# Two gain spreads and the sample's row spread: from DMA to ScalarE and TensorE in a decoder layer

## The diff under test

`gains[2]` (the channel mixer's gain, a second place for it) is copied on ScalarE from `gains[1]`, and not loaded. Tile 0's normed rows are spread by TensorE into `xn_now` in place of three DMAs and a VectorE copy; TensorE does it ahead of the v picks from 216 on, once VectorE is done with picks 0 to 255. Of the last norm's weights, 4 equal rows are loaded, and TensorE and ScalarE spread them to 128 rows behind the fourth query head of the second pass.

```diff
+GAIN_Y_AFTER = HEADS[1][3]
+SAMPLE_ROWS_AT = FIRST[0] - LEAD + 4
...
             jobs.extend((kind, g, c) for kind in ("query", "score") for c in (2 * head, 2 * head + 1))
+            if g and head == GAIN_Y_AFTER:
+                jobs.extend(("gain_y", half) for half in range(2))
...
             sp.wait_ge(att_done, 5)
-            sp.dma_start(gains[2], a["norm_ffn"].broadcast_to([128, D])).then_inc(ld_gain, 16)
...
             load_w(OUT_1 + 4, Q_1 + 4)
-            sp.wait_ge(xs_ready, 1)
-            for s in range(1, 4):
-                sp.dma_start(xs[NS * s:NS * (s + 1), :], xs[0:NS, :]).then_inc(spread_x, 16)
             load_w(Q_1 + 4, Q_1 + 8)
             sp.wait_ge(out_c, 16 * H)
-            sp.dma_start(gain_y, a["norm_final"].broadcast_to([128, D])).then_inc(ld_gain_y, 16)
+            sp.dma_start(gain_y[0:4, :], a["norm_final"].broadcast_to([4, D])).then_inc(ld_gain_y, 16)
             load_w(Q_1 + 8, len(UNITS))
...
+            def sample_rows():
+                pe.wait_ge(u_free, FIRST[0])
+                pe.wait_ge(xs_ready, 1)
+                for half in range(2):
+                    for s in range(4):
+                        ins = pe.matmul(xn_now[NS * s:NS * (s + 1), half * 512:(half + 1) * 512], ident[0:NS, 0:NS],
+                                        xs[0:NS, half * 512:(half + 1) * 512], start=True, stop=True, skip_group_check=True)
+                ins.then_inc(xn_ready, 1)
+
+            def final_gain():
+                pe.wait_ge(ld_gain_y, 16)
+                for half in range(2):
+                    p = job(("gain_y", half))
+                    pe.matmul(p[:, :], sel[:, 0, :], gain_y[0:4, half * 512:(half + 1) * 512], start=True, stop=True).then_inc(pp_full, 1)
...
                     if at == 0:
                         pe.wait_ge(z_ready, part + 1)
+                    if n == SAMPLE_ROWS_AT:
+                        sample_rows()
...
             for head in HEADS[1]:
                 query_head(1, head)
+                if head == GAIN_Y_AFTER:
+                    final_gain()
...
                 if EO[t] == 0:
-                    dve.wait_ge(ld_gain_y, 16)
+                    for half in range(2):
+                        evacuated(dve, ("gain_y", half))
...
-                    else:
-                        dve.wait_ge(spread_x, 48)
-                        dve.tensor_copy(xn_now[:, :], xs).then_inc(xn_ready, 1)
                     dve.wait_ge(xn_ready, EO[t] + 1)
...
-            dve.wait_ge(ld_gain, 48)
+            dve.wait_ge(gain_kept, 1)
             dve.scalar_tensor_tensor(out=xs[0:NS, :], in0=x[0:NS, 0, :], scalar=rstd[0:NS, 1, 0:1],
...
             faded(3)
             keep()
+            act.wait_ge(ld_gain, 32)
+            act.wait_ge(att_done, 5)
+            A(gains[2], gains[1], ACT.Copy).then_inc(gain_kept, 1)
...
             for head in HEADS[1]:
                 query_head(1, head)
+                if head == GAIN_Y_AFTER:
+                    for half in range(2):
+                        filled(act, ("gain_y", half))
+                        A(gain_y[:, half * 512:(half + 1) * 512], bank(("gain_y", half))[:, :], ACT.Copy).then_inc(free(("gain_y", half)), 1)
```

More of the change, by code:

```diff
@@ L447, in build @@
         x_sums, sumsq2, rstd2, xn_ready, xs_ready = sem("x_sums"), sem("sumsq2"), sem("rstd2"), sem("xn_ready"), sem("xs_ready")
-        spread_x = sem("spread_x")
+        gain_kept = sem("gain_kept")
         scores_read, picked, picked_v = sem("scores_read"), sem("picked"), sem("picked_v")
@@ L1228, in dot_product @@
                         dve.wait_ge(rstd2, which + 1)
-                        dve.wait_ge(ld_gain, 16 * (which + 1))
+                        if which == 2:
+                            dve.wait_ge(gain_kept, 1)
+                        else:
+                            dve.wait_ge(ld_gain, 16 * (which + 1))
                         dve.scalar_tensor_tensor(out=xn_now[:, :], in0=x[:, t, :], scalar=rstd[:, 1, t:t + 1], in1=gains[which],
                                                  op0=ALU.mult, op1=ALU.mult).then_inc(xn_ready, 1)
-                    else:
-                        dve.wait_ge(spread_x, 48)
-                        dve.tensor_copy(xn_now[:, :], xs).then_inc(xn_ready, 1)
                     dve.wait_ge(xn_ready, EO[t] + 1)
```

## The program it belongs to

```python
xp = xp + mo                                   # mixer's output
xp = xp + peer_ffn(rmsnorm(xp, norm_ffn[l]), w_query[l], keys1[l], keys2[l], u_experts[l], v_experts[l])
...
y_prompt = rmsnorm(xp, norm_final)
# peer_ffn, for each row xt:
u_sel = u_tab[experts]                         # 128 experts a row
act = gelu(einsum('nd,nhkd->nhk', xt, u_sel))
z = gate * act
return einsum('nhk,nhkd->nd', z, v_tab[experts])
```

## Where the time went without the edit

| | before |
|---|---|
| timed, median of 3 | 1610.63 us (1609.94 to 1611.43) |
| profiled execution: first to last instruction | 1810.9 us |
| PE busy | 1110.1 us (61%) |
| DVE busy | 1030.4 us (57%) |
| ACT busy | 272.6 us (15%) |
| POOL busy | 1084.8 us (60%) |
| moved by DMA | 643.92 MB, mean 356 GB/s |
| of it by the gathers' queue q0 | 570.49 MB, 81.7% of 16 engines |
| mean granted TensorE clock | 0.750 |

### Profiler output for the unedited kernel

How to read it: one execution, slowest core, us unless ns; L and a number is a source line. 1 busy time by engine, 2 the same in 40 slices (tenths; PEclk the granted TensorE clock), 3 DMA queues, 4 the chain that set the end, 5 groups by cost and what they waited for, 6 DMA issues and landing times.

```text
span 1810.9 us, 16579 instructions
## 1 busy us (share of the span) xinstructions
PE 1110.1 (61%) x5557; PEld 544.0 (30%) x5557; DVE 1030.4 (57%) x2682; ACT 272.6 (15%) x656; POOL 1084.8 (60%) x1180
## 2 busy tenths in 40 slices
PE   9977999897778889953333377433333334433355
PEld 8974444365654755620000011100000000000001
DVE  5577756457565684765667865565665444444420
ACT  3422343221210332210000000000000001000000
POOL 5334356555456545666756766666666666666663
PEclk9988999899778879986665578766555566556557
DMA  7887899999998999999989999999999999999997
GB/s 241 327 308 258 324 338 377 365 341 344 402 345 310 366 345 391 411 389 376 382 333 358 390 364 383 366 372 371 366 370 370 367 370 372 380 368 370 370 369 274
DMA packets 178652, 643.92 MB, mean 356 GB/s; under 512 B 21728, under 2 KB 21736, under 8 KB 178440
## 3 DMA queue, kind: packets, MB, share of 16 engines
q0 software_dynamic: 156672, 570.49, 81.7%
q1 hardware_dynamic: 21320, 70.28, 10.8%
q10 hardware_dynamic: 576, 2.10, 0.3%
HBM read 637.24 MB, written 5.16 MB: 355 GB/s over the span
## 4 chain that ended last, share of the span: by engine, by line
PE 32%; DVE 21%; POOL 17%; another core or an unknown queue 14%; issue 12%; DMA 1%; ACT 1%; SPq 0%; DVEq 0%; POOLq 0%; ACTq 0%
PE pp L763 14%; POOL ring L721 8%; DVE ring L1239 6%; PE y L1056 5%; PE pp L773 4%; POOL w_ring L721 2%; POOL act_T L721 2%; DVE w_ring L1239 2%; POOL C_sample L721 2%; PE pp L842 2%; DVE act_T L1239 2%; DVE C_sample L1239 1%; POOL keys_T L721 1%; PE pp L1013 1%
## 5 line engine op out<-in xcount | busy, mean ns | idle before, releaser
L721 POOL DMA_INDIRECT ring<-in_u_experts,expert_idx x316 | 304.5, 964 | 281.1 <-issue 79.0
L721 POOL DMA_INDIRECT ring<-in_v_experts,expert_idx_by_token x342 | 329.3, 963 | 219.9 <-remote 90.5
L1239 DVE SCALAR_TENSOR_TENSOR ring<-ring,x_normed 128x1024 f32<-128x1024 f32 x316 | 372.9, 1215 | 134.3 <-DMA ring<-in_u_experts,expert_idx 105.5
L1056 PE MATMUL a<-ring,z_columns 128*32 128x512 f32 x660 | 213.3, 956 | 178.9 <-DMA ring<-in_v_experts,expert_idx_by_token 106.6
L763 PE MATMUL pp<-act_T,w_ring 128*128 128x128 f32 (+2 forms) x1216 | 281.7, 393 | 12.7 <-ACT act_T L1920 4.8
L1056 PE MATMUL y<-ring,z_columns 128*32 128x512 f32 x792 | 229.8, 772 | 77.5 <-DMA ring<-in_v_experts,expert_idx_by_token 49.3
L763 PEld LDWEIGHTS pp<-act_T,w_ring 128*128 128x128 f32 x1216 | 191.4, 203 | 103.4 <-issue 94.4
L1056 PE MATMUL a<-w_ring,z_columns 128*32 128x512 f32 x124 | 77.3, 967 | 78.1 <-DMA ring<-in_v_experts,expert_idx_by_token 48.6
L773 PE MATMUL pp<-w_ring,act_T 128*128 128x128 f32 (+1 forms) x832 | 111.1, 294 | 22.0 <-issue 10.7
L1056 PEld LDWEIGHTS a<-ring,z_columns 128*32 128x32 f32 x660 | 36.8, 146 | 271.6 <-issue 270.8
L773 PEld LDWEIGHTS pp<-w_ring,act_T 128*128 128x128 f32 (+1 forms) x832 | 103.6, 189 | 35.5 <-issue 33.4
(11 more groups left out here) (355 smaller groups left out, 1802.5 us busy)
## 6 DMA issues: line engine op xcount, KB each, us to landing
w_ring<-in_w_all SPq DMA_DIRECT2D x100, 512.0 KB
ring<-in_w_all SPq DMA_DIRECT2D x12, 512.0 KB, 9.6
ring<-in_v_experts,expert_idx_by_token POOLq DMA_INDIRECT x342
ring<-in_u_experts,expert_idx POOLq DMA_INDIRECT x316
x_res<-in_x_prompt SPq DMA_DIRECT2D x4, 512.0 KB, 15.7
C_sample<-in_state_C SPq DMA_DIRECT2D x4, 512.0 KB
out_C_s<-C_sample ACTq DMA_DIRECT2D x4, 512.0 KB
out_y_p<-x_res SPq DMA_DIRECT2D x16, 128.0 KB
```

The lines of the kernel that those rows point to most:

```text
L721: pool.indirect_dma_start(out=slot[s], out_offset=None, in_=a["u_experts"] if kind == "u" else a["v_experts"], in_offset=bass.IndirectOffs ...
L1056: ins = pe.matmul(total[low:low + 32, half * 512:(half + 1) * 512], zcols[:, part % 2, lo:lo + 32], rhs, start=False, stop=True, skip_grou ...
L1239: dve.scalar_tensor_tensor(out=slot[s], in0=slot[s], scalar=1.0, in1=xn_now[:, :], op0=ALU.mult, op1=ALU.mult, accum_out=dots[:, part % 4, ...
```

## Expected

Two limits were taken to alternate: TensorE in the query heads, DMA in the later gathers. Transfer -3.4 us, chain +2.0 and +2.5 us, less than half surviving: about -1.5 us, 1609 us, 8 in 10 between 1603 and 1616.

## On the chip

Change in run time: +0.27%.

| | before | after |
|---|---|---|
| timed, median of 8 | 1610.17 us (1606.45 to 1611.43) | 1613.36 us (1608.61 to 1616.95) |
| ratio after to before | | 1.0027 (95%: 1.0014 to 1.0040) |
| profiled execution: first to last instruction | 1810.9 us | 1611.1 us |
| moved by DMA | 643.92 MB, mean 356 GB/s | 642.50 MB, mean 399 GB/s |

The change makes the kernel slower: by the ratio 0.27%, or 4.3 us (2.3 to 6.4); the two medians differ by 3.2 us. The 1.42 MB have gone from the DMA as reckoned.

A forecast was written before the change was run, and what follows sets the result against it.

The forecast's parts named there:

- The saving of 3.4 us at most: DMA loads and row copies removed: 1.42 MB less at 414 GB/s, credited with at most 3.4 us.
- The products cost 2.0 us: Behind the fourth query head, TensorE-bound: two added 512-column products, estimated at 2.0 us from a 7.97 us query stage.
- The sample spread costs VectorE 2.5 us, where GpSimd waits for VectorE: Sample rows: 16 TensorE records (3.30 us) replace a 1.22 us VectorE copy; VectorE loses 2.5 us where GpSimd waited 5.09.
- Less than half of the delays survives, since the DMA catches up later: Later gathers, DMA share 0.92 and 0.86: under half of the +2.0 and +2.5 us chain delays was expected to remain.
- ScalarE's added copy, about 1 us, falls into its idle time: On ScalarE: the added copy, about 1 us, was claimed to fall into idle time, so nothing was added to the sum.
- The way to the other side, 1615 us by both delays whole: Both delays reach the gathers whole, saved transfers only lengthen GpSimd's waits: 1610.6 + 4.5 us; slower by over 0.2% had 0.25.

## Afterwards

### Why the prediction was wrong

The change was forecast to gain 1.5 us (1609 us). It lost 4.3 us by the ratio of the runs (1.0027); the medians are 1613.36 and 1610.17 us.

Main cause: TensorE's two products for the last norm's weights stand at a place where ScalarE has an exp and gelu step with two table loads to do before it empties their PSUM bank. TensorE was held up 7.7 us there (18.22 us against 10.56 us from the scores to the end of the next queries), GpSimd waited 10.44 us for v buffers instead of 2.78 us, and the DMA stream, full there before, missed 9.8 us of transfer. With this spread alone taken back the kernel took 1605.17 us, 0.9984 of before; with this spread alone made it took 1616.02 us, 1.0040 of before.

- *The saving of 3.4 us at most.* The bytes are right: 1.42 MB less were moved, and a full stream carries 419 GB/s. Two things that the sum left out nearly cancel. Where the three copies of the sample rows run, the DMA moves 365 GB/s for 10 us at a full share, 1.3 us short, so they held it longer than their bytes say. And with these copies gone and the last norm's weights loaded as before, the DMA fell to 365 GB/s for 10 us later on, behind a wait of GpSimd for TensorE, 1.3 us again; what set that dip is not shown.
- *The products cost 2.0 us.* This is the term that failed. Their own time came near, 2.23 us, but not by sound working: the 32 records of 7.97 us that it was scaled from have 288 columns each (128x288 in the timeline), not 256, which gives 1.8 us. What was left out is who empties the bank: 3.01 us of wait while ScalarE ran its exp and gelu step (642.63 to 646.03 us), and 2.4 us (10.41 against 7.97) of next queries at a lower clock (0.50 from 646.8 to 651 us). The trace of before had it to read. ScalarE loads a table right behind the fourth head's scores there too (timeline, the profile of 1810.9 us):

```profile
738.79 0.27 ACT L2124 ACTIVATE region<-pp 32x128 f32<-32x128 f32 x1
739.08 1.28 ACT L2153 ACT_TABLE_LOAD   x1
...
740.96 1.28 ACT L2156 ACT_TABLE_LOAD   x1
```

With ScalarE's copies put ahead of this step the kernel took 1610.27 us, 1.0003 of before, the queries 7.96 us, and the missed transfer between 640 and 680 us fell from 9.8 to 4.2 us; so wait and clock are most of the loss. The step's two table loads took 1.28 us each. The Trainium skill, "ScalarE: Activation LUTs", section "What ACT_TABLE_LOAD costs", gives about 1283 ns for the load, and the trace agrees; it adds a drain that brings a switch to about 2.66 us, and here the trace differs: the first exp began 1.29 us after the load's start, and the load 0.02 us after the copy before it.
- *The sample spread costs VectorE 2.5 us, where GpSimd waits for VectorE.* Wrong both ways: VectorE waited 10.24 us there, and it cost no time that these runs can see. With the sample rows spread by DMA as before, and the rest of the change kept, the kernel took 1613.40 us, as with the whole change. GpSimd issued through, and the DMA moved 420 GB/s meanwhile. The 5.09 us wait of GpSimd for VectorE that the term rested on was read from a profiled execution with slower transfers (369 GB/s in its last stage, against 419 in a second profile of the same kernel); in the second profile GpSimd has no such wait.
- *Less than half of the delays survives, since the DMA catches up later.* This failed with the same reading. The stage behind was taken to have room (DMA share 0.86 to 0.92); in an execution of the timed length it stands at 1.02 to 1.03, so a hole ahead of it is lost for good. So the 7.7 us on TensorE came out as 7 to 8 us of missed transfer: between 650 and 680 us 7.5 us in the changed kernel, 7.0 us with the last norm's spread alone.
- *ScalarE's added copy, about 1 us, falls into its idle time.* ScalarE got two kinds of copies. For those that empty the bank, 1.09 us, this failed: ScalarE was not idle there, and they began 3.4 us late, behind its exp and gelu step. The copy of the other gain, 1.04 us, was not tried by itself; the kernel with it and the sample spread, and without the last norm's spread, was faster than before, so it costs little.
- *The way to the other side, 1615 us by both delays whole.* The number came near by luck: of its two delays one cost nothing that these runs can see, and the other was nearly four times as long (7.7 against 2.0 us).

Open: whether TensorE's clock fell in the changed kernel because of the wait or because of the products themselves. It was 1.00 during the products and 0.67 on average over the 3.0 us of wait.

### What to carry to other kernels

When a product is put into a busy engine's stream, price the engine that empties its bank: look at what that engine does next at that place, table loads above all, and put the emptying ahead of it or the product elsewhere. Where transfers fill the rest of the program, 1 us that the DMA misses is about 1 us of time. A wait of GpSimd is not yet that: in a profile of the kernel before (1605.7 us) it waited 6.28 us for TensorE and the DMA kept 418 GB/s (599 to 605 us), while the wait of 10.44 us in the changed kernel opened the hole. Before a profile's idle shares are used as room, hold its span against the timed runs: 1810.9 against 1610 us told that its room need not be there in the timed ones.

### What the runs showed of the hardware

With the last norm's two products one head later TensorE had no wait at all, and yet its granted clock fell to the lower of its two levels, 1.2 GHz, right behind them. Windows of that run (us, PE, PEld, DVE, ACT, POOL busy, PEclk, DMA share, GB/s):

```profile
658.20:660.20 2.00, 2.00 (x6) 0.61 (x5) 1.97 (x12) 1.37 (x4) 1.53 (x2) 0.98 1.04 426
660.20:662.00 1.80, 1.80 (x5) 1.37 (x5) 1.66 (x14) 0.60 (x1) 1.35 (x2) 0.50 1.02 417
662.00:664.00 2.00, 2.00 (x6) 1.45 (x6) 1.90 (x9) 0.00 (x0) 1.45 (x2) 0.62 1.01 414
664.00:666.00 2.00, 2.00 (x10) 1.57 (x9) 2.00 (x5) 0.00 (x0) 1.63 (x2) 1.00 1.04 424
```

TensorE is busy in every microsecond; from 658.2 to 660.2 us it runs the two products, which use 4 of 128 rows. With the products behind the fourth head, and ScalarE's copies of them put ahead of its exp and gelu step, they were followed by a clock of 1.00 (647.4 to 655 us). Products of few rows can thus be followed by a slower clock, but not each time.

The three on-chip copies of the sample rows, 128 KB each, take more of the DMA than their bytes: from 590 to 600 us the three profiles with them show 365 GB/s at a share of 1.03, the four without them 419 GB/s.

The same kernel's transfers ran at two rates in two profiled executions, 369 and 419 GB/s in the last stage; what set the slower one no run here shows.
